# Hyena's spectra in local attention's steps, streams in fours, zero rows for 64-row matmuls, half of the output weights outside the slots

**Profile.** One profiled execution on the slowest core, in us unless ns is written; L12 is line 12 of the kernel. 1 busy time (PEld: TensorE's weight loads), 2 busy tenths in 40 slices (PEclk: granted clock), 3 DMA queues, 4 the chain that ended last, 5 costly groups with the idle time before them and its releaser, 6 DMA issues.

```text
span 1778.3 us, 24859 instructions; the slowest of 8 cores (1764.7 to 1778.3 us)
## 1 busy us (share of the span) xinstructions
PE 1625.9 (91%) x8940; PEld 770.2 (43%) x8940; DVE 628.5 (35%) x953; ACT 599.4 (34%) x945; POOL 275.3 (15%) x389
## 2 busy tenths in 40 slices
PE   3699999988889989999999999998788998999997
PEld 1244444554432344444444444455343334444443
DVE  2511212356773344121132111135677424422213
ACT  1511102544675415111052111154457541611102
POOL 1111100134301320000001110013440123000000
PEclk9899999966996799999999999997699669999999
DMA  9999764421602294654458875341161219353342
GB/s 181 178 158 160 128 112 84 73 41 51 115 10 48 35 163 76 130 108 91 74 97 147 158 140 90 57 88 40 38 113 27 48 24 158 56 95 72 52 78 95
DMA packets 44654, 164.08 MB, mean 92 GB/s; under 512 B 5486, under 2 KB 14807, under 8 KB 34936
## 3 DMA queue, kind: packets, MB, share of 16 engines
q0 software_dynamic: 30656, 143.93, 47.1%
q1 hardware_dynamic: 13880, 18.56, 3.4%
HBM read 296.94 MB, written 9.45 MB: 172 GB/s over the span
## 4 chain that ended last, share of the span: by engine, by line
PE 79%; ACT 6%; issue 5%; DMA 4%; DVE 3%; SPq 1%; POOL 1%; ACTq 0%; DVEq 0%; POOLq 0%
PE pp L724 17%; PE pp L706 16%; PE pp L708 16%; PE pp L826 4%; PE pp L1870 4%; PE pp L2071 3%; PE pp L1849 2%; PE pp L2149 2%; DMA sb_xT<-xT 2%; PE pp L820 2%; DMA sb_slot<-wo 2%; PE pp L1852 2%; PE pp L1888 1%; ACT sb_arena L1931 1%; PE pp L1846 1%
## 5 line engine op out<-in xcount | busy, mean ns | idle before, releaser
L706 PE MATMUL pp<-sb_hT,sb_slot 128*128 128x512 bf16 x1408 | 336.6, 382 | 13.9 <-ACT sb_hT L628 13.9
L708 PE MATMUL pp<-sb_hT,sb_slot 128*128 128x512 bf16 x1408 | 333.9, 380 | 0.0
L724 PE MATMUL pp<-sb_arena,sb_slot 128*128 128x512 bf16 x1408 | 306.5, 379 | 4.8 <-DVE sb_arena L759 4.8
L759 DVE TENSOR_TENSOR sb_arena<-sb_arena,pp 128x512 bf16<-128x512 f32 x176 | 120.7, 687 | 504.5 <-ACT sb_arena L745 504.5
L745 ACT ACTIVATE sb_arena<-pp 128x512 f32<-128x512 f32 x176 | 104.6, 596 | 482.3 <-PE pp L708 482.2
L706 PEld LDWEIGHTS pp<-sb_hT,sb_slot 128*128 128x128 bf16 x1408 | 135.9, 98 | 177.6 <-issue 22.3
L708 PEld LDWEIGHTS pp<-sb_hT,sb_slot 128*128 128x128 bf16 x1408 | 138.1, 98 | 167.5 <-issue 2.5
L724 PEld LDWEIGHTS pp<-sb_arena,sb_slot 128*128 128x128 bf16 x1408 | 136.7, 98 | 168.7 <-issue 5.5
L608 ACT ACTIVATE sb_sqb<-sb_xT 128x512 bf16<-128x512 f32 x112 | 64.9, 622 | 315.1 <-DVE sb_xT L682 298.5
L682 DVE SCALAR_TENSOR_TENSOR sb_xT<-pp,sb_Gcoef,sb_xT 128x512 f32<-128x512 f32 x96 | 71.3, 750 | 265.7 <-PE pp L724 233.1
L1870 PE MATMUL pp<-sb_arena 128*128 128x512 bf16 (+3 forms) x272 | 91.3, 433 | 35.5 <-ACT sb_arena L1931 26.9
(11 more groups left out here) (218 smaller groups left out, 1698.1 us busy)
## 6 DMA issues: line engine op xcount, KB each, us to landing
sb_slot<-gu POOLq DMA_DIRECT2D x44, 1024.0 KB, 10.2
sb_arena<-w_ada POOLq DMA_DIRECT2D x72, 512.0 KB, 13.6
sb_slot<-dn POOLq DMA_DIRECT2D x32, 704.0 KB, 6.3
sb_slot<-dftF POOLq DMA_DIRECT2D x8, 1024.0 KB, 14.9
sb_slot<-dftG POOLq DMA_DIRECT2D x8, 1024.0 KB, 9.5
sb_xT<-xT SPq DMA_DIRECT2D x8, 512.0 KB, 30.9
sb_slot<-win POOLq DMA_DIRECT2D x4, 1024.0 KB, 8.9
sb_slot<-wo POOLq DMA_DIRECT2D x4, 1024.0 KB, 15.7
```

Source lines behind the costliest of these rows:

```text
L706: pe.matmul(pg[:], lhsT=s3[:, k, jj * 128:(jj + 1) * 128], rhs=g.hT[:, k, CH(c)], start=k == 0, stop=k == 7)
L708: i_ = pe.matmul(pu[:], lhsT=s3[:, k, 256 + jj * 128:256 + (jj + 1) * 128], rhs=g.hT[:, k, CH(c)], start=k == 0, stop=k == 7)
L724: i_ = pe.matmul(g.ps[(o + 2) % 6][:], lhsT=s3[:, j, :], rhs=g.aT[:, j, CH(c)], start=j == 0, stop=j == NFF - 1)
L759: dve.tensor_tensor(out=g.aT[:, 2 * i + jj, CH(c)], in0=g.sg[:, u % 3, :], in1=g.ps[2 * (u % 3) + 1][:], op=ALU.mult).then_inc(s["ff_a"])
```

**Timings so far.**

- median of 3 runs: 1781.42 us (1780.57 to 2018.79)
- profiled execution: 1779.34 us
- its span, slowest core (5): 1778.3 us
- spans of all cores: 1764.7 to 1778.3 us
- mean granted clock, all cores: 0.916 to 0.923
- PE busy: 1625.9 us (91%)
- DVE, ACT, POOL busy: 628.5, 599.4, 275.3 us

**Reference program.**

```python
aq, ak, av, ao, ai, af, bq, bk, bv, cq, ck, cv, du = split_in(h @ p['w_in'])
ya, _, _ = mlstm_bidir(aq, ak, av, ao, ai, af, st_f, st_b, p)     # 4 heads, 64 wide, two directions
yb = attend_blocks(qB, kB + cached, vB + cached, None)            # global attention
yc = swa_banded(qC, kC, vC, sk, sv, _sink(p['sinks']))            # context + window of 128 either side
yd = hyena_mixer(du, p)
y = jnp.concatenate([ya, yb, yc, yd], -1) @ p['w_out']

def hyena_mixer(u, p):
    uc = sum(cw[j] * up[:, j:j + L] for j in range(SHORT_CONV)) + p['conv_b']   # up: u padded by 1
    x0, x1, v = jnp.split(uc.astype(F32), HY_ORDER + 1, axis=-1)
    z = x1 * v
    zf = jnp.fft.rfft(z, n=2 * L, axis=1); hf = jnp.fft.rfft(hyena_filter(L, p), n=2 * L, axis=0)
    yf = jnp.fft.irfft(zf * hf[None], n=2 * L, axis=1)
    return (x0 * (yf[:, L // 2:L // 2 + L] + z * p['hyena_bias'])).astype(u.dtype)
```

**Modification.**

- `PART` puts four matmuls of a stream in each step: 24 steps (2 to 25) in place of 36. ACT's part of a stream moves one step later, behind the next exponential, and DVE's too. `TURN` moves to steps 28 to 35.
- F is taken out of `pe_hyena` and dealt out by `FPART`: 6, 5 and 5 matmuls in each three steps from 38 to 61, into two PSUM banks in place of eight (`pe_spec`). ACT's copies (`act_spec`), DVE's products (`dve_spec`) and POOL's follow one to two steps later. POOL forms its product in one buffer in place of two, with a wait for the tile before.
- The keys of mLSTM and of local attention get a buffer per half with zeros in the other 64 rows (`akp`; `ks0`, `ks1`), and `pcT` gets zeros in rows 64 to 127, so that all these matmuls use 128 rows. POOL writes the zeros: five memsets per layer ahead of its mLSTM work, two behind its attention projections. Splitting the keys makes two copies of one: on DVE (`dve_mlstm_f`, four more per layer) and on ACT (`act_proj_keys`, two more).
- wo0 leaves `PLAN` and gets a place of its own that is free once attention's last product is done; POOL loads it behind G3. POOL's wait ahead of the second FFN's loads moves from the first to the twelfth tile of `pe_wout`, and gu2_2 is loaded ahead of that wait.

```diff
-        + ["A1", "A2", "AG", "AS", "D1", "D2", "F0", "F1", "F2", "F3", "G0", "G1", "G2", "G3", "wo0", "wo1"]
+        + ["A1", "A2", "AG", "AS", "D1", "D2", "F0", "F1", "F2", "F3", "G0", "G1", "G2", "G3", "wo1"]
...
-        g.nc.gpsimd.wait_ge(s["rs_ps"], (3 * l + 1) * 16 + 1)
+        g.nc.gpsimd.wait_ge(s["rs_ps"], (3 * l + 1) * 16 + WO_AT[3, 1] + 1)
...
-        dve.tensor_copy(out=m.ak[:, ti - 2, CH(c)], in_=g.ps[ti % 2][:]).then_inc(s["ml_ak"])
+        dve.tensor_copy(out=m.akp[0:64, 2 * (ti - 2), CH(c)], in_=g.ps[ti % 2][0:64, :])
+        dve.tensor_copy(out=m.akp[64:128, 2 * (ti - 2) + 1, CH(c)], in_=g.ps[ti % 2][64:128, :]).then_inc(s["ml_ak"])
...
+    pool.memset(m.pcT[64:128, :], 0.0).then_inc(s["zeros"])
+    for h in range(4):
+        rows = slice(64, 128) if h % 2 == 0 else slice(0, 64)
+        pool.wait_ge(s["zeros"], 7 * l + h + 1)
+        pool.memset(m.akp[rows, h, :], 0.0).then_inc(s["zeros"])
...
-            rows = slice(64 * y, 64 * y + 64)
-            x = pe.matmul(g.ps[2 + y][:, TK(n)], lhsT=m.ak[rows, n % 2, TK(t)], rhs=m.aqT[rows, n % 2, TK(t)], start=True, stop=True)
+            x = pe.matmul(g.ps[2 + y][:, TK(n)], lhsT=m.akp[:, 2 * (n % 2) + y, TK(t)], rhs=m.aqT[:, n % 2, TK(t)], start=True, stop=True)
...
-PART = {2 + 3 * k + j: (k, j) for k in range(12) for j in range(3)}
-LUMP = {x: k for x, (k, j) in PART.items() if j == 2}
-TURN = {NGX + 4 + 2 * t: t for t in range(8)}
+PART = {2 + 2 * k + j: (k, j) for k in range(12) for j in range(2)}
+LUMP = {x: k for x, (k, j) in PART.items() if j == 1}
+TURN = {28 + t: t for t in range(8)}
+FPART = {NGX - 2 + 3 * ft + j: (ft, j) for ft in range(8) for j in range(3)}
+FCUT = (0, 6, 11, 16)
...
-            rows = slice(64 * (h // 2), 64 * (h // 2) + 64)
-            k = pe.matmul(o, lhsT=a.ks[rows, TK(mt)], rhs=a.qs[rows, h % 2, qs], start=True, stop=mt < 2)
+            k = pe.matmul(o, lhsT=(a.ks1 if h // 2 else a.ks0)[:, TK(mt)], rhs=a.qs[:, h % 2, qs], start=True, stop=mt < 2)
...
+def pe_spec(g, l, ft, j):
...
+    if j == 0:
+        pe.wait_ge(*landed(g, l, nm))
+    for n in range(FCUT[j], FCUT[j + 1]):
+        x, t = n // 8, n % 8
+        if t == 0 and ft:
+            pe.wait_ge(s["h_zc"], 16 * l + 2 * ft - 1 + x)
+        c0 = x * 256 + ft % 2 * 128
+        i = pe.matmul(g.ps[6 + x], lhsT=s3[:, t, c0:c0 + 128], rhs=h.zh[:, t, :], start=t == 0, stop=t == 7)
+        if t == 7:
+            i.then_inc(s["hy_f"])
...
+        if x in FPART:
+            pe_spec(g, l, *FPART[x])
         pe_pv(g, l, x)
...
+def act_spec(g, l, ft, x):
+    act, s, h = g.nc.scalar, g.s, g.h
+    act.wait_ge(s["hy_f"], 16 * l + 2 * ft + x + 1)
+    if ft >= 2 and x == 0:
+        act.wait_ge(s["h_pa"], 16 * l + 2 * (ft - 1))
+        act.wait_ge(s["h_pq"], 16 * l + 2 * (ft - 1))
+    act.activation(out=h.Z[:, 2 * (ft % 2) + x, :], in_=g.ps[6 + x], func=AF.Copy).then_inc(s["h_zc"])
...
-        if x in LUMP:
-            act_stream(g, l, LUMP[x])
+        if x - 1 in LUMP:
+            act_stream(g, l, LUMP[x - 1])
+        if x - 1 in FPART:
+            ft, j = FPART[x - 1]
+            if j:
+                act_spec(g, l, ft, j - 1)
...
-    for nm in ("G3", "wo0", "wo1", "gu2_0", "gu2_1"):
+    pool_load(g, l, "G3")
+
+    pool.wait_ge(s["m_pv"], NX * (l + 1))
+    pool.wait_ge(s["st_v1"], 64 * (l + 1))
+    pool.dma_start(out=g.wo0, in_=g.w["wo"][l, 0]).then_inc(s["ld_wo"], 16)
+    for nm in ("wo1", "gu2_0", "gu2_1", "gu2_2"):
         pool_load(g, l, nm)
```

More of the change, by code:

```diff
@@ L903, in pe_mlstm_w @@
         pe.wait_ge(s["ml_pct"], l + 1)
+        pe.wait_ge(s["zeros"], 7 * l + 5)
     if u < 2:
@@ L1838, in pe_qk @@
         pe.wait_ge(s["p_fs"], 6 * l + 6)
+        pe.wait_ge(s["zeros"], 7 * l + 7)
         pe.wait_ge(s["ld_sm"], 16 * (l + 1))
@@ L1886, in pe_stream @@
     s3 = slot3(g, l, nm)
-    for y in range(3 * j, min(3 * j + 3, 8)):
+    for y in range(4 * j, 4 * j + 4):
         i = pe.matmul(g.ps[6 + k % 2], lhsT=s3[:, y, col:col + 128], rhs=g.hT[:, y, CH(k % 2)], start=y == 0, stop=y == 7)
-    if j == 2:
+    if j == 1:
         i.then_inc(s["h_pf"])
@@ L2023, in dve_turn, with dve_spec @@
     dve.tensor_copy(out=h.zh[:, t, 0:256], in_=g.ps[6 + t % 2].bitcast(BF16)[:, 0:256]).then_inc(s["h_zt"])
+def dve_spec(g, l, ft):
+    dve, s, h = g.nc.vector, g.s, g.h
+    Z, PA = h.Z[:, 2 * (ft % 2):2 * (ft % 2) + 2, :], h.PA[:, 2 * (ft % 2):2 * (ft % 2) + 2, :]
+    dve.wait_ge(s["h_zc"], 16 * l + 2 * ft + 2)
+    for x in range(2):
+        dve.tensor_tensor(out=PA[:, x, :], in0=Z[:, x, 0:256], in1=Z[:, x, 256:512], op=ALU.mult).then_inc(s["h_pa"])
+    dve.wait_ge(s["h_pa"], 16 * l + 2 * ft + 2)
+    dve.tensor_tensor(out=spec(h, ft)[:, 0, :], in0=PA[:, 0, :], in1=PA[:, 1, :], op=ALU.subtract).then_inc(s["h_y0"])
 def dve_attn(g, l):
[L2027 to L2029 removed]
+    for x in range(NX + 4):
+        if x - 2 in LUMP and LUMP[x - 2] % 2:
+            dve_stream(g, l, LUMP[x - 2] // 2)
         if x - 1 in TURN:
@@ L2034, in dve_attn, with spec @@
                 dve_attn_norm(g, l, i)
-    for i in range(16):
-        if ENDS[i] + (1 if i < 8 else 3) >= NX:
-            dve_attn_norm(g, l, i)
+        if x - 2 in FPART and FPART[x - 2][1] == 2:
+            dve_spec(g, l, FPART[x - 2][0])
+def spec(h, ft):
+    return (h.Y0 if ft < 4 else h.Y1)[:, ft % 4]
 def pool_attn(g, l):
@@ L2141, in pe_wout @@
     for o, (dt, c) in enumerate(WO_ORDER):
-        nm = "wo%d" % (dt // 4)
-        s3 = slot3(g, l, nm)
-        pe.wait_ge(*landed(g, l, nm))
+        if dt < 4:
+            s3 = g.wo0.rearrange("p (k n) -> p k n", k=8)
+            pe.wait_ge(s["ld_wo"], 16 * (l + 1))
+        else:
+            s3 = slot3(g, l, "wo1")
+            pe.wait_ge(*landed(g, l, "wo1"))
         r = nn * 16 + o
@@ L2219, in pool_program @@
         pool_hyena(g, l)
-        pool_ffn(g, l, 2, 2, [(l + 1, "gu0_%d" % i) for i in range(4)] if l + 1 < NL else [])
+        pool_ffn(g, l, 2, 3, [(l + 1, "gu0_%d" % i) for i in range(4)] if l + 1 < NL else [])
 def sp_program(g):
```

139 lines of the change are left out of this document (63 added, 76 removed).

**Forecast.** PE at half clock, where 64-row matmuls are mixed in, was taken to bound mLSTM and local attention. Per layer -38.9 - 4.7 - 6.4 + 1 = -49.0, -98 for both, gives about 1684 us; range 1664 to 1724.

**Outcome.** New time over old: 0.950, so faster.

The changed kernel takes **1693.4 us** in the median, the kernel before 1782.6 beside it on the same chip: a ratio of **0.950 (0.9477 to 0.9522)**. The forecast was 1684 us, which is 0.945 of the time before. It is faster, about 9 us less so than forecast, and the time lies within the range given. One execution of each kernel took far longer (1898.78 and 2018.79 us; in the first the cores of one die show a clock of 0.82 to 0.83) and is left out of the ratio. The profiled execution spans 1690.4 us on its slowest core (3), against 1778.3 before: -87.9.

What follows compares the result with a forecast made beforehand.

Steps and rivals of the forecast that it cites:

- Streams: Global attention, steps 2 to 25: 24 steps of 1.73 us, 41.5 us of PE, plus 5 us because DVE is late.
- One full hit: Streams: one normalisation directly ahead of DVE's set delays an exponential; with small remainders taken as 5 us, bounds 0 and 16.
- Steps 26 to 37: Global attention after the streams: ACT's pace, 12 x 1.02 us, with 2 us for transposes, 14.2 us.
- 2 us for transposes that wait behind a normalisation: Allowance in steps 26 to 37, included in their 14.2 us, for transposes delayed by DVE's normalisation.
- Local attention with F: Step 38 to attention's end: 50.6 us of PE at clock 1.00 plus 1.8 us at the end, 52.4 us.
- All these matmuls have 128 rows: Local attention with F: reason given, along with PE having no gap, for taking the clock as 1.00.
- Rival 3: Local attention stays at 1.2 GHz, F now too: 103 us instead of 52.4; 1802 us with mLSTM's clock low; chance 0.05.
- mLSTM: mLSTM iterations: clock rises, DVE becomes the bound, its 1.17 us wait for PE goes; -6.4 us per layer, bounds 0 and -8.
- rival 1: mLSTM's clock stays low because PE, waiting for DVE, is no longer dense: 1702 us; chance 0.15.
- G and wo0: F's end to the output weights: wo0 lands 17 us after attention's end; -4.7 us per layer, bounds -6.5 and -2.
- Added work: Memsets and extra key copies on POOL, DVE and ACT: +1 us per layer, range 0 to 3.
- rival 4: Streams cost nothing extra, wo0 lands in time, mLSTM reaches its bound: 1667 us; chance 0.10, below 1664 0.05.

Runs made afterwards that it cites:

- E10: Changed kernel with the streams' raw tile doubled, so ACT's even copy waits for an older set: 1688.9 us, 0.9486 of the kernel before.
- E5: Changed kernel with four transposes sharing a PSUM bank, two pairs per step in steps 28 to 31: 1689.4 us, 0.9480 of the kernel before.
- E2: Changed kernel with only local attention's scores back at 64 rows, F still dealt out: 1711.6 us, 0.9609 of the kernel before.
- E3: Changed kernel with F back behind local attention, keys' zero rows kept: 1725.3 us, 0.9683 of the kernel before.
- E4: Changed kernel with F back behind local attention and its scores at 64 rows: 1748.5 us, 0.9817 of the kernel before.
- E1: Changed kernel with only the mLSTM's matmuls back at 24 and 64 rows: 1707.4 us, 0.9581 of the kernel before.
- E12: Changed kernel with only the mLSTM's scores back at 64 rows, gate rows keeping their zeros: 1693.8 us, 0.9506 of the kernel before.
- E6: Changed kernel with wo0 loaded early, behind F3, into an unread half of the normalised input's tile: 1687.4 us, 0.9468 of the kernel before.

**Why the prediction was right, and where it was off.**

**Streams: right in size and place.** Forecast 41.5 + 5; measured 47.4, and 41.1 with the wait taken away (E10), so the floor and the surcharge of 6.3 are both shown. "One full hit": the wait of 4.02 us, behind a normalisation and a set. Of the 6.3 us, PE is idle for 4.45; the other 1.85 is more busy time than E10's 41.1, and this is a slice at half clock, behind PE's longest wait in the streams, 2.8 us. The prediction had no term for it, so the size is in part luck. The slice:

```profile
490.10:493.40 3.30, 2.86 (x7) 1.02 (x8) 0.16 (x1) 3.21 (x5) 2.22 (x2) 0.50 0.02 5
```

**Steps 26 to 37: the mis-sized term.** 14.2 forecast, 20.0 measured, and this is more than the whole miss per layer. Two things failed. First, the step said exponentials come at ACT's own 1.02 us; five of them, in ACT's timeline, come about 1.17 apart (519.05, 520.02, 521.39, 522.46, 523.74):

```profile
519.05 1.02 ACT L1974 ACTIVATE sb_arena<-pp 128x1024 bf16<-128x1024 f32 x1 [0.41 <-PE pp L1868]
520.02 1.11 ACT L1974 ACTIVATE sb_arena<-pp,sb_cflags 128x1024 bf16<-128x1024 f32 x1
521.39 2.09 ACT L1974 ACTIVATE sb_arena<-pp 128x1024 bf16<-128x1024 f32 x2 [0.26 <-PE pp L1868]
523.74 1.02 ACT L1974 ACTIVATE sb_arena<-pp 128x1024 bf16<-128x1024 f32 x1 [0.25 <-PE pp L1868]
```

An exponential, the product behind it and the scores behind that follow one another, so ACT waits for PE's scores in between; twelve times 0.15 is +1.8. And the last odd stream's two parts on ACT (0.61 + 1.24) fall into these steps, which I had left with the streams. Second, "2 us for transposes that wait behind a normalisation" counted one wait where there are two, of 2.1 and 1.2 us, each behind one of the two normalisations in these steps; E5 gets 3.1 back. Together these are 4.9 of the 5.8 us; the other 0.9 is not accounted for.

**Local attention with F: right.** Forecast 52.4, measured 51.7, clock 1.00. The reason was half right. "All these matmuls have 128 rows" is not needed for the clock: E2 has the 64-row scores and 1.00. What the zeros spare is the switch that the prediction itself had priced at 0.10 us from the earlier trace rows: 96 of them, 9.9 us.

**Rival 3, the other side, falls.** It needed a low clock with F dealt out; not even 64-row keys bring it (E2). The Trainium skill ("TensorE: Matmul & The Clock Gate", section "What's actually happening") has the clock follow how busy PE has been. In its plain form that does not order the levels here: E3 and E4 have the same matmuls, with the same columns, in the same order, and only the active rows of the scores differ; E3 shows 0.99 and E4 0.69, and PE is the busier one in E4. Nor do 64-row scores by themselves give the low level: E2 has them at 1.00, and E4 has both levels.

What starts the low level is not shown. In the kernel before, PE waits ahead of both slow places and the clock falls right behind the wait, on all eight cores and in both layers. On core 5 it is 4.54 us ahead of the mLSTM's iterations and 2.22 us ahead of local attention, where the clock is low from 542.84 for 54 us, to the end:

```profile
368.94 0.22 PE L1239 MATMUL pp<-sb_arena 128*128 128x65 bf16 x1 [4.54 <-POOL sb_arena L1189]
...
541.20 0.59 PE L1870 MATMUL pp<-sb_arena 128*128 128x512 bf16 x2 [2.22 <-ACT sb_arena L1931]
```

In the change the first wait is still there, 4.6 us, and the clock falls behind it too, but it is back after 3.4 us (in one case 6.8), where it stayed low for 34 to 61 us in the kernel before and in E1. So the filled rows shorten the low stretch there and do not prevent the fall. The second wait is 1.2 us in the change, and no fall follows it. E4 shows that with 64-row scores the low level also comes without such a wait: it has none over 1 us ahead of local attention, and its clock falls 11 us or more into it and comes and goes. That may be why it is less steadily low than the kernel before, with the same scores, masks and products. What share the shorter wait has in the change's 1.00 there is a rival that no run settles.

**mLSTM: right in sign and place, undersized.** -6.4 forecast, -7.8 and -7.5 measured, inside the bounds; rival 1 falls, with 0.95 over the iterations. DVE is not the only bound that is left: within the eight iterations PE waits 6.0 us in five times for POOL's key products, which stand behind POOL's query products of 1.16 us each:

```profile
PE pp L1253 <- POOL sb_arena L1203: 6.0, 5, 2.0
```

These waits are new; the 4.6 us ahead of the first iteration stood there before as 4.5. DVE's wait for PE, which was to go, is 2.6 us in three times where it was 8.1 in six. And "PE is never idle" was not exact for the mLSTM before: it was busy 42.99 of 46.10 us.

The price of the fill was read rightly: the pairs are lost and cost 0.2 us per iteration off the path (E12). The Trainium skill ("TensorE: Matmul & The Clock Gate", section "Why this matters for your kernels") says that matmuls with few rows run concurrently when each lands in a distinct row group, and that a single one takes the same time as a full one. E12 agrees with the first (0.40 us in pairs, 0.61 without) and E2 with the second: its two 64-row scores of 512 columns take 0.53 us, which is 0.10 for the switch and twice 0.216. The rule does not speak of the clock, and the clock decided: the same 299 matmuls kept PE busy 35.88 us in E1 in place of 21.92.

**G and wo0: right.** -4.7 forecast, -4.1 and -3.8 measured; wo0 landed 17.5 us after attention's end where 17 was taken. PE's wait of 2.5 us is within the 3 named, but in the second layer the same core waits 3.5, which the prediction had listed as a sign of being wrong; wo0 is that close to being late. What I did not see is that the wait can cost twice: behind it the output weights start with 3.4 us at 0.53 on this core, and in 7 of 16 cases in all; E6 got that back too.

**Added work: nothing to be seen on the path**, forecast +1. A slice at half clock at the second FFN's start (the last window above), 1.7 us per layer, was in no term. It stands behind a wait of PE for ACT of 3.4 us, which was there before as 3.3. Over eight cores and two layers the slice follows in 13 of 16 cases in the change, in 12 in E5 and in 5 in the kernel before; why it is more frequent now is open. With it all remaining stages come to +0.35 per layer.

In sum per layer, against the forecast: streams +0.9, steps 26 to 37 +5.8, the rest of attention -0.5, G and wo0 +0.7, mLSTM -1.2, remaining stages -0.65: +5.05. Twice that is the difference between -98 and -87.9. The range's lower end, 1664, stands under rival 4's name, whose own sum is 1667; nothing hangs on the 3 us.

**What to carry to other kernels.**

Before filling rows or dealing work out, read from the shapes which matmuls stream with few rows where the clock is low, and from the waits which idle time of PE stands ahead of that stretch: full-row work put between them can lift the clock by itself, and filled rows then pay through spared switches. When side work is packed into fewer steps, walk the in-order engine that serves it past every long instruction (here a 3.36 us reciprocal ahead of 0.2 us copies), and give each hand-over a second buffer before moving work to the engine that was waiting. A gain in one stretch that leaves its helper late is given back in the next, so fix both together (E10 alone 1689, with E5 and E6 1670).
